# The sample's last cache head moved into the feed-forward, and two heads' cache keys staged as bf16

## The diff under test

Ahead of the key stage GpSimd issues 16 copies from HBM to HBM, which write the float32 key pieces of cache heads 1 and 2 as bf16 into scratch; the loads of those heads read the scratch. The cache steps are spread differently over the attention steps. The last head's value pairs 2 and 3, its transposes, the sample's output product and the sample's norm are placed inside the first four units of the feed-forward. Those units run on the 1024 prompt tokens alone. The sample joins at the fifth unit; its part of the first four units is computed after units 6 and 7. For this the last head's output weights, and the first group's gate and up weights, are loaded a second time (2 and 4 MB in bf16), into the prompt's key and value buffers and the cache ring.

```diff
-M_FROM = (0, 4, 8, 12, 16, 20, 24, 30, 35, NSTEP)
+M_FROM = (0, 6, 10, 14, 18, 23, 30, 35, 40, NSTEP + 4)
 CSTEP = [(m, s - M_FROM[m]) for m in range(9) for s in range(M_FROM[m], M_FROM[m + 1])]
-SAMPLE_AT = {9: 0, 17: 1, 28: 2, 37: 3}
+CASTS = list(range(16, 24)) + list(range(32, 40))
+NCAST = len(CASTS)
+SAMPLE_AT = {11: 0, 19: 1, 31: 2}
...
+    k.cast = nc.dram_tensor("cast", [NCAST, 128, 2048], BF16, kind="Internal").ap()
...
-        k.freed[j] = NSTEP
+        k.freed[j] = NSTEP + 4
+    for i in range(2):
+        k.freed[k.wxo[3][i]] = PAIR - 1
+        for blocks in (k.wgate, k.wup):
+            k.freed[blocks[0][i]] = NSTEP + 1 + 2 * i
...
+    if h == 3:
+        k.used[k.wxo[h][cb // 2]] = ("p_b", (h, w))
...
-    for j in k.wxo[h]:
-        pe.wait_ge(*W.landed(j))
+    for i in range(2):
+        pe.wait_ge(*(W.landed(k.wxo[h][i]) if h < 3 else S["d_e%d" % i].at("xo")))
     pe.wait_ge(*S["a_sT"].at(h))
...
+        b = sample_bank(h, cb)
+        if h < 3:
...
+        elif cb >= 2:
+            pe.wait_ge(*S["v_xo"].at(h, 8, cb - 2))
+        w = W.tile(k.wxo[h][cb // 2]) if h < 3 else k.dlast[cb // 2]
...
+def pe_ffn_sample_in(k, pe, jg, ju):
+
+    S, W = k.S, k.W
+    for b in range(2):
+        pe.wait_ge(*S["a_silu"].at(3, b))
+        pe_proj_tb(k, pe, jg, 0, k.hT, TB[b], b).then_inc(*S["p_first"].tick("gate", 4, b))
+    pe.wait_ge(*W.landed(ju))
+    for b in range(2):
+        pe.wait_ge(*S["v_hid"].at(3, b))
+        pe_proj_tb(k, pe, ju, 0, k.hT, TB[b], 3 + b).then_inc(*S["p_first"].tick("up", 4, b))
     pe_norm(k, pe, 34)
     pe.wait_ge(*S["v_nev"].at(34))
-    for i, (j, what) in enumerate(((jg, "gate"), (ju, "up"))):
-        pe_proj_tb(k, pe, j, 0, k.hT, TB[2], FFN_FIRST[i][2]).then_inc(*S["p_proj"].tick(what, 0))
+    pe_proj_tb(k, pe, jg, 0, k.hT, TB[2], 2).then_inc(*S["p_proj"].tick("gate", 4))
+    pe_proj_tb(k, pe, ju, 0, k.hT, TB[2], 5).then_inc(*S["p_proj"].tick("up", 4))
...
+def pe_ffn_again(k, pe, what):
+
+    S = k.S
+    s0 = 0 if what == "gate" else 2
+    for c in range(4):
+        pe.wait_ge(*S["d_e%d" % (s0 + c // 2)].at(what))
+        w = k.again[s0 + c // 2].rearrange("p (a b) -> p a b", a=KC)
+        for kc in range(KC):
+            ins = pe.matmul(psf(k, 6 + s0 // 2, 128, 128 * c), w[:, kc, 128 * (c % 2):128 * (c % 2) + 128], k.hT[:, kc, TP:T], start=kc == 0, stop=kc == KC - 1)
+    ins.then_inc(*S["p_sg"].tick(what))
+
...
+def pe_cache_step(k, pe, step):
+
+    m, off = CSTEP[step]
+    for p in pairs_at(m, off):
+        (pe_cache_keys if m % 2 == 0 else pe_cache_values)(k, pe, m // 2, p)
...
                 pe_ffn_first(k, pe, jg, ju, held)
+                pe_cache_step(k, pe, NSTEP)
             else:
                 pe.wait_ge(*W.landed(jg))
             for c in range(2):
                 i = 4 * g + 2 * j + c
                 if i == 0:
                     continue
-                pe.wait_ge(*(S["v_hid"] if i == 1 else S["a_silu"]).at(i - 1, 2))
-                pe_proj(k, pe, jg, c, k.hT, TB, 0).then_inc(*S["p_proj"].tick("gate", i))
+                if i == 4:
+                    pe_ffn_sample_in(k, pe, jg, ju)
+                    continue
+                tbs, last = (TB, 2) if g > 0 else (TBP, 1)
+                if i == 3:
+                    pe_cache_turn(k, pe, 7)
+                pe.wait_ge(*(S["v_hid"] if i == 1 else S["a_silu"]).at(i - 1, last))
+                pe_proj(k, pe, jg, c, k.hT, tbs, 0).then_inc(*S["p_proj"].tick("gate", i))
                 if c == 0:
                     pe.wait_ge(*W.landed(ju))
-                pe.wait_ge(*S["v_hid"].at(i - 1, 2))
+                pe.wait_ge(*S["v_hid"].at(i - 1, last))
                 if i % 4 == 0 and g >= 2:
                     pe.wait_ge(*S["v_dn"].at(g - 2, NT - 1, 3))
-                pe_proj(k, pe, ju, c, k.hT, TB, 3).then_inc(*S["p_proj"].tick("up", i))
+                pe_proj(k, pe, ju, c, k.hT, tbs, 3).then_inc(*S["p_proj"].tick("up", i))
+                if g == 0:
+                    pe_cache_step(k, pe, NSTEP + i)
+                if i == 3:
+                    pe_xo_sample(k, pe, 3, held)
+                if i in (6, 7):
+                    pe_ffn_again(k, pe, "gate" if i == 6 else "up")
             k.used[jg] = ("p_proj", ("gate", i))
             k.used[ju] = ("p_proj", ("up", i))
...
+            if g == 0:
+                pe.wait_ge(*S["v_hid"].at("sample"))
...
+        if i == 2:
+            act_cache_front(k, act, 7)
+        if i == 3:
+            act_cache_turn(k, act, 7)
+        if i == 4:
+            act.wait_ge(*S["v_xo"].at(3, 8, 3))
+            act_norm(k, act, 34, k.xres[:, 8, :])
+        for b, (t0, n) in enumerate(TBP if i < 4 else TB):
+            act.wait_ge(*(S["p_first"].at("gate", i, b) if i in (0, 4) and b < 2 else S["p_proj"].at("gate", i)))
+            if i > 0 and (i > 4 or b < 2):
...
+                for cb in range(4):
+                    dve_xo_add(k, dve, 3, 8, cb)
+            if i == 7:
+                dve.wait_ge(*S["p_sg"].at("up"))
+                dve.wait_ge(*S["a_sg2"].at("gate"))
+                dve.tensor_tensor(out=k.hid[:, 0, :, TP:T], in0=k.gss.rearrange("p (c l) -> p c l", c=4), in1=psf(k, 7).rearrange("p (c l) -> p c l", c=4),
+                                  op=ALU.mult).then_inc(*S["v_hid"].tick("sample"))
...
+        if n in CASTS:
+            src = k.cast[CASTS.index(n)]
+            pool.wait_ge(*S["d_cast"].total())
+        else:
+            src = (k.ck if i < 8 else k.cv)[hd, i % 8]
+        pool.dma_start(out=k.ring[:, n % 4, :], in_=src).then_inc(*S["d_c%d" % (n % 4)].tick(n))
+
+    def cast(m):
+        hd, i = divmod(CASTS[m], 16)
+        pool.dma_start(out=k.cast[m], in_=(k.ck if i < 8 else k.cv)[hd, i % 8]).then_inc(*S["d_cast"].tick(m))
...
+    for m in range(NCAST):
+        cast(m)
...
-    for step in range(NSTEP):
+    for step in range(NSTEP + 4):
         for _ in range(2 * len(pairs_at(*CSTEP[step]))):
             if n < 64:
                 cache(n)
             n += 1
+        if step == NSTEP - 1:
+            pool.wait_ge(*S["p_xo"].at(3, 7, 3))
+            for i in range(2):
+                pool.dma_start(out=k.MKV[:, i, :], in_=k.w_xo[6 + i]).then_inc(*S["d_e%d" % i].tick("xo"))
         while done + 2 < len(k.W.blocks) and k.freed[done - NSLOT] <= step:
             weights(done, done + 1)
             done += 1
+    pool.wait_ge(*S["p_xo"].at(3, 8, 3))
+    for i in range(2):
+        pool.dma_start(out=k.again[i], in_=k.w_gate[i]).then_inc(*S["d_e%d" % i].tick("gate"))
+    pool.wait_ge(*S["p_sv"].at(3, 3))
+    for i in range(2):
+        pool.dma_start(out=k.again[2 + i], in_=k.w_up[i]).then_inc(*S["d_e%d" % (2 + i)].tick("up"))
     weights(done, k.wgate[NG - 1][0])
-    pool.wait_ge(*S["p_xo"].at(3, 7, 3))
+    pool.wait_ge(*S["p_sg"].at("gate"))
     for i in range(2):
         pool.dma_start(out=k.MKV[:, i, :], in_=k.w_down[2 * (NG - 1) + i]).then_inc(*S["d_v%d" % i].tick("down"))
     weights(k.wgate[NG - 1][0], len(k.W.blocks))
```

More of the change, by code:

```diff
@@ L42 @@
 STEPS = ([(("xq", 1, u), (), ((0, u),)) for u in range(8)]
-         + [(("xq", 2, u), ((0, 2 * u), (0, 2 * u + 1)) if u < 4 else (), ((1, 2 * u - 8), (1, 2 * u - 7)) if u >= 4 else ()) for u in range(8)]
+         + [(("xq", 2, u), ((0, 2 * u), (0, 2 * u + 1)) if u < 4 else (), tuple((1, 4 * u - 24 + i) for i in range(4)) if u >= 6 else ()) for u in range(8)]
          + [(("xq", 3, u), ((1, 2 * u), (1, 2 * u + 1)) if u < 4 else (), ()) for u in range(8)]
@@ L92 @@
     "p_ss v_h3 a_se p_sT a_pTs p_sv a_os p_oT a_sT "
-    "a_silu v_hid p_dn v_dn a_fss a_fms v_frs v_fsum v_y"
+    "p_sg a_sg2 a_silu v_hid p_dn v_dn a_fss a_fms v_frs v_fsum v_y"
 ).split()
@@ L96 @@
     "d_norm d_idb d_cst d_mask d_rot d_rotp d_mem d_srp d_sr0 d_sr1 d_sr2 d_so0 d_so1 d_so2 d_mst0 d_mst1 d_mvo0 d_mvo1 d_sc d_scp d_scs "
-    "d_sb0 d_sb1 d_x0 d_x1 d_x2 d_x3 d_w0 d_w1 d_w2 d_w3 d_c0 d_c1 d_c2 d_c3 d_m4 d_g d_y0 d_y1 "
-    "d_xa0 d_xa1 d_xa2 d_xa3 d_xa4 d_xb0 d_xb1 d_xb2 d_xb3 d_v0 d_v1 d_v2 d_v3"
+    "d_sb0 d_sb1 d_x0 d_x1 d_x2 d_x3 d_w0 d_w1 d_w2 d_w3 d_cast d_c0 d_c1 d_c2 d_c3 d_m4 d_g d_y0 d_y1 "
+    "d_xa0 d_xa1 d_xa2 d_xa3 d_xa4 d_xb0 d_xb1 d_xb2 d_xb3 d_e0 d_e1 d_e2 d_e3 d_v0 d_v1 d_v2 d_v3"
 ).split()
@@ L272, in declare @@
     k.hid = k.RA[:, 0:8 * T].rearrange("p (a k t) -> p a k t", a=2, k=4)
-    k.gsb = k.RA[:, 8 * T:10 * T].bitcast(F32)
+    k.gsb, k.gss = oof[:, 0:T], oof[:, T:T + 512]
+    k.again = [k.MKV[:, 0, :], k.MKV[:, 1, :], k.RA[:, 8 * T:8 * T + 4096], k.RA[:, 8 * T + 4096:8 * T + 8192]]
     k.gbc = k.RH[:, 0:2 * D].bitcast(F32)
@@ L347, in pview, with xn3_of @@
     return k.PS[:, b0:b0 + 3, :].rearrange("p b n -> p (b n)")[:, 0:ntok]
+def xn3_of(k, n):
+    return k.xn3[1 if n == 34 else n % 2]
 def norm_psum(k, n):
-    b0 = 4 + 2 * (n % 2) if n < 26 else 4
+    b0 = 4 + 2 * (n % 2) if n < 26 else 4 if n < 34 else 6
     return k.PS[:, b0:b0 + 2, :].rearrange("p b n -> p (b n)").bitcast(BF16)
@@ L395, in pe_norm @@
```

(49 more changed lines are left out.)

## The computation

```python
def memory_xattn_sublayer(x, ln_g, w_xq, w_xo, mk, mv):
    B, T, _ = x.shape
    h = rmsnorm(x, ln_g)
    q = (h @ w_xq).reshape(B, T, XA_HEADS, XA_DIM).astype(jnp.float32)
    s = jnp.einsum('bthd,bnhd->bhtn', q, mk.astype(jnp.float32)) * (XA_DIM ** -0.5)
    p = jax.nn.softmax(s, axis=-1)
    o = jnp.einsum('bhtn,bnhd->bthd', p, mv.astype(jnp.float32)).reshape(B, T, D_MODEL)
    return x + o.astype(x.dtype) @ w_xo

def ffn_sublayer(x, ln_g, w_gate, w_up, w_down):
    h = rmsnorm(x, ln_g)
    return x + (jax.nn.silu(h @ w_gate) * (h @ w_up)) @ w_down
...
        yp = memory_xattn_sublayer(yp, ln_xa_g[l], w_xq[l], w_xo[l], mk_p, mv_p)
        ys = memory_xattn_sublayer(ys, ln_xa_g[l], w_xq[l], w_xo[l], cache_mem_k[l], cache_mem_v[l])
        yp = ffn_sublayer(yp, ln_ffn_g[l], w_gate[l], w_up[l], w_down[l])
        ys = ffn_sublayer(ys, ln_ffn_g[l], w_gate[l], w_up[l], w_down[l])
```

## Baseline

| What | Before |
|---|---|
| Time, median of 3 runs | 2287.94 us (2287.51 to 2291.5) |
| Profiled execution, time | 2288.38 us |
| Its span on the slowest core (core 4) | 2286.1 us |
| Spans of the 8 cores | 2268.1 to 2286.1 us |
| TensorE busy | 2134.3 us (93%) |
| VectorE / ScalarE / GpSimd busy | 848.8 / 483.0 / 114.0 us |
| Chain that ended last | TensorE 86%, DMA 7%, VectorE 3%, issue 2% |
| HBM read / written | 398.01 / 20.59 MB |

### Profiler output for the unedited kernel

How to read it: one execution, slowest core, us unless ns; L and a number is a source line. 1 busy time by engine, 2 the same in 40 slices (tenths; PEclk the granted TensorE clock), 3 DMA queues, 4 the chain that set the end, 5 groups by cost and what they waited for, 6 DMA issues and landing times.

```text
span 2286.1 us, 32804 instructions; the slowest of 8 cores (2268.1 to 2286.1 us)
## 1 busy us (share of the span) xinstructions
PE 2134.3 (93%) x12892; PEld 1097.3 (48%) x13136; DVE 848.8 (37%) x1287; ACT 483.0 (21%) x971; POOL 114.0 (5%) x219
## 2 busy tenths in 40 slices
PE   4999999999998998888677999999999999999998
PEld 2445555555554564344333554454444544445443
DVE  3425677752221142244254013414234042340417
ACT  2433456640000042222254000000000000000013
POOL 0000000000000000111110000000000000000000
PEclk8999999999999999999899999999999999999999
DMA  9433257879669836988981443334433344435324
GB/s 236 138 94 56 38 102 183 180 165 191 106 100 164 165 64 112 167 146 144 163 155 38 74 74 58 72 56 74 74 59 71 56 74 74 74 58 96 68 56 166
DMA packets 47396, 242.43 MB, mean 106 GB/s; under 512 B 5648, under 2 KB 8208, under 8 KB 25616
## 3 DMA queue, kind: packets, MB, share of 16 engines
q0 software_dynamic: 30960, 178.30, 46.1%
q1 hardware_dynamic: 16288, 62.03, 8.2%
HBM read 398.01 MB, written 20.59 MB: 183 GB/s over the span
## 4 chain that ended last, share of the span: by engine, by line
PE 86%; DMA 7%; DVE 3%; issue 2%; ACT 1%; POOL 0%; DVEq 0%; SPq 0%; another core or an unknown queue 0%; ACTq 0%; POOLq 0%
PE PS L364 42%; PE PS L1113 12%; PE PS L424 5%; PE PS L412 5%; PE PS L776 4%; PE PS L841 3%; PE PS L1086 2%; DMA RA<-ck 2%; PE PS L881 2%; DMA RX<-xs 2%; PE PS L374 1%; PE PS L397 1%; DMA RA<-cv 1%; PE PS L706 1%; DMA RX<-xprev 1%
## 5 line engine op out<-in xcount | busy, mean ns | idle before, releaser
L364 PE MATMUL PS<-RH,SL 128*128 128x512 bf16 (+2 forms) x5504 | 919.6, 325 | 8.9 <-DVE RX L1658 2.0
L364 PEld LDWEIGHTS PS<-RH,SL 128*128 128x128 bf16 x5616 | 474.2, 98 | 451.0 <-issue 3.2
L1912 DVE TENSOR_TENSOR RA<-RA,PS 128x512 bf16<-128x512 f32 x132 | 65.3, 549 | 624.6 <-PE PS L364 623.6
L1113 PE MATMUL PS<-SL,RA 128*128 128x512 bf16 x1270 | 280.9, 379 | 2.2 <-DVE RA L1912 0.3
L1965 DVE TENSOR_TENSOR RX<-RX,PS 128x512 f32<-128x512 f32 x360 | 245.2, 686 | 73.2 <-PE PS L1113 52.5
L1476 ACT ACTIVATE RA<-PS 128x512 f32<-128x512 f32 x132 | 55.5, 492 | 909.6 <-PE PS L364 900.3
L1113 PEld LDWEIGHTS PS<-SL,RA 128*128 128x128 bf16 x1296 | 125.6, 98 | 154.8 <-issue 4.9
L412 PE MATMUL PS<-RH,SL 128*128 128x512 bf16 (+2 forms) x790 | 136.3, 323 | 3.0 <-DVE RA L1699 0.8
L776 PE MATMUL PS<-SL,RA 128*128 128x512 bf16 x563 | 126.5, 384 | 7.2 <-DVE RX L1797 6.3
L841 PE MATMUL PS<-RH,SL 128*128 128x512 bf16 (+1 forms) x654 | 120.1, 338 | 3.5 <-DVE RX L1861 1.1
L412 PEld LDWEIGHTS PS<-RH,SL 128*128 128x128 bf16 x816 | 67.6, 97 | 62.9 <-issue 1.4
(11 more groups left out here) (211 smaller groups left out, 1637.0 us busy)
## 6 DMA issues: line engine op xcount, KB each, us to landing
SL<-w_in POOLq DMA_DIRECT2D x24, 1024.0 KB, 12.3
SL<-w_gate POOLq DMA_DIRECT2D x22, 1024.0 KB, 8.0
SL<-w_up POOLq DMA_DIRECT2D x22, 1024.0 KB, 8.0
SL<-w_down POOLq DMA_DIRECT2D x20, 1024.0 KB, 8.0
RA<-ck POOLq DMA_DIRECT2D x32, 512.0 KB, 9.9
RA<-cv POOLq DMA_DIRECT2D x32, 512.0 KB, 8.5
RX<-xp SPq DMA_DIRECT2D x13, 1024.0 KB, 8.6
RX<-xprev SPq DMA_DIRECT2D x8, 1024.0 KB, 18.1
```

The lines of the kernel that those rows point to most:

```text
L364: ins = pe.matmul(psf(k, b0 + i, n), w[:, kc, 128 * c:128 * c + 128], src[:, kc, t0:t0 + n], start=kc == 0, stop=kc == KC - 1)
L1113: ins = pe.matmul(psf(k, down_bank(n)), k.hid[:, g % 2, k_, 128 * t:128 * t + 128], w[:, k_, co:co + 512], start=k_ == 0, stop=k_ == 3)
L1912: dve.tensor_tensor(out=k.hid[:, g % 2, i % 4, t0:t0 + n], in0=k.gsb[:, t0:t0 + n], in1=psf(k, bank, n), op=ALU.mult).then_inc(*S["v_hid"] ...
```

## Timing with the edit

The edit cost 0.78% of the run time.

The kernel became slower. Two of its runs took 2306.20 and 2307.16 us, against 2287.93 us before: a ratio of 1.0078, with a 95% interval of 1.0054 to 1.0103, or some 18 us. In its two other runs, 2479.12 and 2493.80 us, and in some runs of the experiments, the cores of one die ran at a lower clock, and all ratios here leave such runs out. The profiled execution took 2306.20 us, its slowest core 2304.5 us.

A forecast was written before the change was run, and what follows sets the result against it. Cross-attention was taken as bound mostly by transfers. A credit of 22 us there and some 4 us at the hand-over, less 3 us allowed for costs, gave net 23 us and 2265 us, range 2250 to 2280.

The forecast's parts named there:

- What bounds the stage: Memory cross-attention, 870 to 1205 us: bound mostly by transfers, with TensorE waiting 37.3 us for cache keys and values.
- What the change saves: Cross-attention: transfer demand falls by about 37 us, to 255 us, under TensorE's 269 us; 22 us of it credited.
- The copies: Cross-attention: sixteen key loads from bf16 scratch fall from 50 to 25 us; the copies' own 50 us of transfers nearly free.
- The move into the feed-forward: Last head's work in the feed-forward: some 4 us saved at the hand-over, 3 us allowed for narrow matmuls and the norm's wait.
- the hand-over: From cross-attention to the feed-forward, TensorE busy 35.6 of 50 us: should lose some 4 us.
- The way to the other side: Cross-attention: ring slots and landing delay set the pace, no gain, copies and reloads stall TensorE; 2296 us, slower 0.05.

## Review

### Why the prediction was wrong

**What bounds the stage: right.** It said that transfers bind cross-attention. TensorE waited 41.5 us for them there before and 62.9 us after, and the runs that changed the time most changed those waits: 33.5 us with the copies alone (0.9966 of the time before), 78.2 us with all of the change but the copies (1.0137). Over the eight cores of all eight kernels that were traced, the mean length of attention rises in the same order as the mean wait on transfers, from 326.9 us with 27.1 us of waits to 363.3 us with 68.0.

**What the change saves: the step that failed.** It said that a fall in the demand on the DMA engines, 37 us, shortens the stage, credited 22 us of it, and gave the new table of cache steps (which attention step each pair of cache pieces is put on) no term at all. The demand did fall, the share of the DMA engines from 0.88 to 0.76 over the same 335 us, some 40 us, but the saving was left as their idle time. Here the stage was not bound by the sum of its transfers, as each load is issued only when a buffer comes free: what counted was what stood in the queue ahead of a load, and how much TensorE work lay over it. The credit was too large even without the new table: with the copies alone the kernel gained 7.8 us, and with the copies and the move on the old table it took 2281.7 and 2285.6 us, still above the predicted 2250 to 2280.

**The main cause: the new spread of the cache steps over the attention steps.** It put the last key pairs of heads 1 and 2 on steps without value products of the prompt, and it released three, three and four weight blocks of 1 MB together right ahead of the last key pairs of heads 1, 2 and 3, where before it was two, two and none. Those three pairs cost 49.7 us of waits. With the old spread put back, and the copies, the move and the reloads kept, no wait on the copied keys is left, and all waits on transfers sum to 28.5 us. Attention then takes 326.9 us in the mean of the eight cores, against 349.0 with the full change, and the kernel took 2281.7 and 2285.6 us, against 2306.2 and 2307.2: some 23 us. The other way round it comes to the same: with the copies alone worth -0.34% and the move alone +0.03%, the change at +0.78% leaves about +1.1%, some 25 us, for the spread.

With the blocks released in ones and twos and the new spread kept, the ratio was 1.0020 and attention took 336.7 us, so the bunching makes about 0.6 of the 1.1%, and 12 of the 22 us in attention. The rest goes with the thinner cover: in that kernel 9.8 and 14.3 us of work lie over the two blocks ahead of the last keys of heads 1 and 2, and TensorE waits 10.8 and 6.0 us, while on the old steps 17.6 and 18.0 us of work lie over two such blocks and there is no wait. At head 3 two blocks still stand ahead of the last keys, with a wait of 8.2 us; on the old steps there are none, and the wait is 1.7. That cover and head 3 make up all of the rest was not shown by a run of its own.

**The order in the queue alone: shown not to be the cause.** With the last key pairs queued ahead of the blocks, waits on keys fell from 49.7 to 2.8 us, and those on values and output weights rose from 13.2 to 51.0 us; the time stayed (1.0059, against 1.0078). With the same blocks released together, the swap only changed which load waited. The Trainium skill, page "DMA: Bandwidth & Descriptors", section "Two DMAs through the same engine are not ordered", says that descriptors of one queue start in order on each engine; the trace agrees as far as it goes: the pair issued at 1001.3 us behind three blocks was used by TensorE only at 1023.0 us.

**The copies: the sign right, the size not.** The bf16 loads were priced at half, 25 us of transfers saved. Landing fell to 5.7 us from 8.6 for a float32 piece, but the copies alone bring 7.8 us (0.9966): TensorE had waited 21.4 us for keys in all, and with the copies alone it waited 11.1 us less for keys and 3.9 us more for values.

**The move into the feed-forward: the sum right, its parts not.** It was given -4 us at the hand-over and +3 behind it; the move alone measured 1.0003 (0.9992 to 1.0015). But from the last value product to the end, where both terms lie, it took 3.0 us more in the mean of the eight cores (1071.1 against 1068.1), and attention 1.5 us less. So the gain at the hand-over did not show, or was eaten behind it; the two were not told apart.

**The way to the other side** that was named was that ring slots and landing delay, not bytes, pace the cache steps, so that attention gains nothing while copies and reloads stall TensorE, 2296 us. It was close to the mechanism, but it blamed copies and reloads for the loss. From 160 to 300 us TensorE was busy for 139.16 of 140 us with the copies in the queue, and for as long in the kernel with the move but no copies; after the last value product the full change needs 2.8 us more than the kernel before (means of 1070.9 and 1068.1).

### What to carry to other kernels

Where buffers are refilled as they come free, a smaller sum of bytes need not pay, and here it paid only as far as waits on transfers fell: before a change of schedule is priced, write down for each load what is queued ahead of it and how many microseconds of TensorE work lie between its issue and its use. Do not release large weight blocks together ahead of small loads that are needed at once, and put the steps with much TensorE work over them; here one block of 1 MB more in front was 6.3 us of wait. When a change bundles a saving with a new schedule, time them apart: here the saving was worth 8 us and the schedule lost 23 to 25.

### What the runs showed of the hardware that was not expected

- The copies from HBM to HBM are dearer than loads of the same pieces. From 160 to 300 us the GpSimd queue was busy for 87.0% of 140 us with the copies alone, against 30.2% before: 79.5 us for 16 copies of 0.5 MB, where the rate of the converting loads gave 50. TensorE did not wait for them, but weight blocks behind them landed after 17.7 us instead of 9.7.
- After a wait of 17.1 us, the 16 matmuls of a key pair took 1.05 us instead of 0.62, and the granted clock from 970 to 1070 us, a mean of stretches at 2.4 and 1.2 GHz, was 0.88 after, against 0.97 with the old spread, where TensorE was busy for 92.1 instead of 76.7 of the 100 us. Here a wait was paid a second time, in the work that followed it.
